# Token sums from one operand, and an earlier first gate in the retention heads

## The edit

VectorE also adds the last square into ACC, and TensorE takes the token sums from ACC alone, with one matmul for a group of 128 tokens in place of two. The second half of the last norm (`end3`) keeps both operands. In the half norms the token sums and the spread of the first half stand one step later, the sums of the second half stand behind the second tile of the opening in place of the first. In the retention heads ScalarE takes the first Silu and the next block of weights ahead of the copies of the head's output, where they stood behind them. In the openings VectorE makes the third tile's low weights one slice sooner.

```diff
@@ last_by_halves
-                    if n == done + 1:
+                    if n == done + 2:
                         half_row_sums(st, 0)
-                    if n == done + 4:
+                    if n == done + 5:
                         half_spread(st, 0)
@@ opening
-                        if m == 0 and h == 0 and kk == 2:
+                        if m == 1 and h == 0 and kk == 2:
                             half_row_sums(branch, 1)
@@ half_row_sums
-                e.wait_ge(*added.at((st, 6, h)))
-                e.wait_ge(*squared.at((st, 7, h)))
+                apart = (st, h) == ("end3", 1)
+                e.wait_ge(*added.at((st, 6 if apart else 7, h)))
                 for tt in (2 * h, 2 * h + 1):
-                    e.matmul(BANK[4][:, tt:tt + 1], ACC[:, ROWS[tt]], ones[:, :], start=True, stop=False)
-                    t = e.matmul(BANK[4][:, tt:tt + 1], SQ[1][:, ROWS[tt]], ones[:, :], start=False, stop=True)
+                    t = e.matmul(BANK[4][:, tt:tt + 1], ACC[:, ROWS[tt]], ones[:, :], start=True, stop=not apart)
+                    if apart:
+                        e.wait_ge(*squared.at((st, 7, h)))
+                        t = e.matmul(BANK[4][:, tt:tt + 1], SQ[1][:, ROWS[tt]], ones[:, :], start=False, stop=True)
@@ row_sums
-                e.wait_ge(*added.at((st, n - 2)))
+                e.wait_ge(*added.at((st, n - 1)))
                 for tt in range(4):
-                    if tt == 0:
-                        e.matmul(BANK[4][:, 0:1], ACC[:, ROWS[0]], ones[:, :], start=True, stop=False)
-                        e.wait_ge(*squared.at((st, n - 1)))
-                    else:
-                        e.matmul(BANK[4][:, tt:tt + 1], ACC[:, ROWS[tt]], ones[:, :], start=True, stop=False)
-                    t = e.matmul(BANK[4][:, tt:tt + 1], SQ[1][:, ROWS[tt]], ones[:, :], start=False, stop=True)
+                    t = e.matmul(BANK[4][:, tt:tt + 1], ACC[:, ROWS[tt]], ones[:, :], start=True, stop=True)
@@ row_sums_of_both
-                e.wait_ge(*squared.at(("gained", 7)))
-                e.wait_ge(*added.at(("gained", 6)))
-                for at, total, last in ((0, ACC, SQ[1]), (4, SUM2, SQ2[1])):
+                e.wait_ge(*added.at(("end1", 7)))
+                e.wait_ge(*added.at(("gained", 7)))
+                for at, total in ((0, ACC), (4, SUM2)):
...
@@ scalar_program, retention heads
                 before("ret_t", 8 * h + 4)
+                ret_silu(e, h, 0)
+                before("ret_t", 8 * h + 5)
                 for et in range(4):
                     e.wait_ge(*matmul.at(("or", h, et)))
...
                     e.activation(OR[:, et, :], BANK[4 + et][:, :], ACT.Copy).then_inc(free_a.did(("or", h, et)))
-                ret_silu(e, h, 0)
-                before("ret_t", 8 * h + 5)
@@ vector_program: behind w_out and ffn1_out
-                if 0 < f < 7:
+                if f:
                     add_square("f1", f)
@@ vector_program: half_adds, branch_end, stream_in
-                for f in tiles[:-1]:
+                for f in (7,) if last else tiles[:-1]:
                     half_add_square(st, f, h, f == tiles[0])
...
                 half_adds(name, st, 0)
+                half_adds(name, st, 0, last=True)
...
                     if k == 2:
                         half_adds(name, branch, 1)
+                        ahead(p.first[to, 2])
                     if k == 3:
-                        ahead(p.first[to, 2])
+                        half_adds(name, branch, 1, last=True)
@@ vector_program, retention heads
-                for f in (1, 2):
+                for f in range(1, 4):
                     add_square(("head", h), f)
```

More of the change, by code:

```diff
@@ L671, in row_sums_of_both @@
                 enter(4, ("sums", "end1"))
-                e.wait_ge(*squared.at(("gained", 7)))
-                e.wait_ge(*added.at(("gained", 6)))
-                for at, total, last in ((0, ACC, SQ[1]), (4, SUM2, SQ2[1])):
+                e.wait_ge(*added.at(("end1", 7)))
+                e.wait_ge(*added.at(("gained", 7)))
+                for at, total in ((0, ACC), (4, SUM2)):
                     for tt in range(4):
-                        column = BANK[4][:, at + tt:at + tt + 1]
-                        e.matmul(column, total[:, ROWS[tt]], ones[:, :], start=True, stop=False)
-                        t = e.matmul(column, last[:, ROWS[tt]], ones[:, :], start=False, stop=True)
+                        t = e.matmul(BANK[4][:, at + tt:at + tt + 1], total[:, ROWS[tt]], ones[:, :], start=True,
+                                     stop=True)
                 t.then_inc(matmul.did(("sums", "end1")))
@@ L1999, in half_add_pair, with half_adds @@
                 e.tensor_tensor(second, second, first, ALU.add).then_inc(added.did((st, q, h)))
-            def half_adds(name, st, h):
+            def half_adds(name, st, h, last=False):
                 tiles = HALVED[K_TILES[name]]
-                for f in tiles[:-1]:
+                for f in (7,) if last else tiles[:-1]:
                     half_add_square(st, f, h, f == tiles[0])
```

## The program it belongs to

```python
def rms_norm_2(x, g):
    xf = x.astype(jnp.float32)
    y = xf * lax.rsqrt(jnp.mean(xf * xf, axis=-1, keepdims=True) + RMS_EPS)
    return (y * g.astype(jnp.float32)).astype(x.dtype)

def retention_mixer(x, w_in, w_out):
    ...
    o = o.transpose(1, 0, 3, 2, 4).reshape(B, S, h, dv)
    o = o * lax.rsqrt(jnp.mean(o * o, axis=-1, keepdims=True) + RMS_EPS)
    o = (o.reshape(B, S, h * dv) * jax.nn.silu(g.astype(jnp.float32))).astype(x.dtype)
    return o @ w_out

def second_block(x, ...):
    h = x
    for layer in range(DEPTH_2):
        ...
        h = h + rms_norm_2(mixed, mix_norm_post[layer])
        normed = rms_norm_2(h, ffn_norm_pre[layer])
        h = h + rms_norm_2(swiglu_ffn(normed, ...), ffn_norm_post[layer])
    return h
```

## The kernel as it stood

| | before |
|---|---|
| median of three runs | 2102.28 us |
| profiled execution, time | 2104.61 us |
| profiled execution, span | 2102.8 us |
| TensorE, matmul busy (share of the span) | 2066.4 us (98%) |
| VectorE busy | 1042.2 us (50%) |
| ScalarE busy | 812.2 us (39%) |
| mean granted TensorE clock | 0.989 |
| chain that ended last | PE 90%, DVE 4%, ACT 2%, issue 1% |

### One profiled run, no edit

One profiled execution on the slowest core, in us unless ns is written; L12 is line 12 of the kernel. 1 busy time (PEld: TensorE's weight loads), 2 busy tenths in 40 slices (PEclk: granted clock), 3 DMA queues, 4 the chain that ended last, 5 costly groups with the idle time before them and its releaser, 6 DMA issues.

```text
span 2102.8 us, 26809 instructions
## 1 busy us (share of the span) xinstructions
PE 2066.4 (98%) x10736; PEld 1728.0 (82%) x10736; DVE 1042.2 (50%) x1812; ACT 812.2 (39%) x1353; POOL 14.3 (1%) x28
## 2 busy tenths in 40 slices
PE   8999999999999999999999999999899999999998
PEld 6788888888877787789988888898788798888887
DVE  6656444434354254344644442367687655444323
ACT  5634333323314333333433322344677653333222
POOL 0000000000000000000000000000000000000000
PEclk9999999999999999999999999999899999999999
DMA  4223233333322232222233333343011022333332
GB/s 158 80 61 107 83 100 91 100 93 93 112 86 71 67 99 65 79 92 91 82 100 100 92 93 101 96 155 114 28 42 41 12 91 81 100 94 97 93 101 68
DMA packets 53547, 184.50 MB, mean 88 GB/s; under 512 B 6010, under 2 KB 8330, under 8 KB 53168
## 3 DMA queue, kind: packets, MB, share of 16 engines
q1 hardware_dynamic: 50976, 171.99, 26.8%
q0 software_dynamic: 2160, 10.63, 1.5%
q10 hardware_dynamic: 288, 0.17, 0.0%
HBM read 180.62 MB, written 2.14 MB: 87 GB/s over the span
## 4 chain that ended last, share of the span: by engine, by line
PE 90%; DVE 4%; ACT 2%; issue 1%; DVEq 0%; ACTq 0%
PE bank L489 68%; PE bank L509 6%; PE bank L649 6%; PE bank L1019 2%; PE bank L883 2%; PE bank L1001 1%; DVE WL L1629 1%; PE bank L873 1%; PE bank L986 1%; PE bank L987 1%; ACT WH L1079 0%; PE bank L686 0%; DVE XT L2059 0%; PE bank L776 0%; PE bank L592 0%
## 5 line engine op out<-in xcount | busy, mean ns | idle before, releaser
L1629 DVE TENSOR_TENSOR WL<-RAW,WH 128x1024 fp32r<-128x1024 f32 (+1 forms) x320 | 384.0, 1204 | 509.9 <-ACT WH L1079 509.2
L489 PE MATMUL bank<-AH,WH 128*128 128x512 f32 x1456 | 573.4, 397 | 2.8 <-DVE T L2248 2.4
L489 PE MATMUL bank<-AL,WH 128*128 128x512 f32 x1456 | 566.7, 393 | 0.0
L489 PE MATMUL bank<-AH,WL 128*128 128x512 f32 x1456 | 565.4, 392 | 0.0
L1079 ACT ACTIVATE WH<-RAW 128x1024 fp32r<-128x1024 f32 (+1 forms) x320 | 331.4, 1041 | 540.2 <-PE bank L489 443.7
L489 PEld LDWEIGHTS bank<-AH,WH 128*128 128x128 f32 x1456 | 275.4, 190 | 60.7 <-DVE T L2248 3.3
L489 PEld LDWEIGHTS bank<-AH,WL 128*128 128x128 f32 x1456 | 275.9, 190 | 58.8
L489 PEld LDWEIGHTS bank<-AL,WH 128*128 128x128 f32 x1456 | 275.8, 190 | 55.8 <-issue 0.7
L1683 DVE TENSOR_TENSOR T<-bank,RS 128x512 f32<-128x512 f32 x156 | 106.2, 686 | 178.6 <-PE bank L489 178.6
L489 PE MATMUL bank<-HH,WH 128*128 128x512 f32 x484 | 188.3, 389 | 0.0
L489 PE MATMUL bank<-HLO,WH 128*128 128x512 f32 x484 | 188.3, 389 | 0.0
(11 more groups left out here) (370 smaller groups left out, 2788.4 us busy)
## 6 DMA issues: line engine op xcount, KB each, us to landing
RAW<-in_ffn_in SPq DMA_DIRECT2D x132, 512.0 KB, 3.6
RAW<-in_ffn_out SPq DMA_DIRECT2D x48, 512.0 KB, 3.5
RAW<-in_ret_t SPq DMA_DIRECT2D x32, 512.0 KB, 3.6
RAW<-in_ffn_out SPq DMA_DIRECT2D x24, 384.0 KB, 3.1
RAW<-in_ret_v SPq DMA_DIRECT2D x16, 512.0 KB, 3.8
RAW<-in_ret_out SPq DMA_DIRECT2D x16, 512.0 KB, 3.6
RAW<-in_w_in_t SPq DMA_DIRECT2D x13, 512.0 KB, 3.7
RAW<-in_nsa_t SPq DMA_DIRECT2D x9, 512.0 KB, 3.6
```

What stands on the lines that cost most here:

```text
L489: t = e.matmul(BANK[b][:, :], wt[:, sl], xx[:, slot(kk) if name == "nsa_out" else kk, :], start=kk == 0 and n == 0, stop=kk == kt - 1 and ...
L1629: e.tensor_tensor(WL[w][:, 0:n], RAW[r][:, 0:n], WH[w][:, 0:n], ALU.subtract).then_inc(w_low.did(v))
```

## On the chip

New time over old: 0.9917, so faster.

The changed kernel takes 2085.07 us (median of four runs, 2083.84 to 2085.94) against 2102.05 us for the kernel before: a ratio of 0.9917, with a 95% interval of 0.9905 to 0.9928. That is 17.0 us less, where 12.0 us were forecast and at most 15.8 us allowed.

What follows compares the result with a forecast made beforehand. TensorE was taken to bound the kernel; 9.3 us of sum matmuls, 2 us of heads' waits and 0.7 us at the openings gave 12.0 us less, so 2090.3 us, between 2086.5 and 2096.0 us 8 times in 10.

Steps and rivals of the forecast that it cites:

- The sums: Token sums in heads, norms and half norms: 42 sum matmuls go at 0.22 us each, 9.3 us less.
- The heads' waits: Retention heads: sums waited 2.3 us for VectorE's additions; with Silu and weights earlier, about 2 us less.
- The openings: Openings waited 1.5 us for low weights; making the third tile's sooner was counted as 0.7 us less.
- The case for a slower kernel: TensorE waits 1.4 us for the last addition at twelve groups of sums: 16.8 us back, 2109.8 us; slower given 0.03.

## Looking back

### Why the prediction had the direction right and the size wrong

**The main cause.** Three things make up the 17.0 us. TensorE issues 42 fewer one-column matmuls, at 0.22 us each, 9.3 us. It no longer stands idle ahead of the retention heads' token sums, 2.9 us. What remains, 4.8 us, is put down to less time at TensorE's lower clock, 1.2 GHz instead of 2.4 GHz: the mean granted clock was 0.9908 over 23 executions of the kernel before and 0.9935 over four of the changed one, close to 6 us of the span. About 3 us of it lay behind the heads' waits, 2.6 to 4.0 us in four comparisons of medians; where the rest lay is not settled. ScalarE's new order in the heads alone, on the old kernel, gained 6.9 us (2102.20 to 2095.34 us); the rest of the change, from there, another 10.3 us (to 2085.07 us).

**The sums, forecast at 9.3 us.** Right. In a head the four matmuls less shorten the sums from 1.77 to 0.81 us, in the double norm (the sums of two norms together) eight less from 3.49 to 1.71 us. When 28 of them were put back, each cost 0.22 us again in the trace.

**The heads' waits, forecast at about 2 us.** The mechanism was right: Silu and weights moved into idle time of ScalarE, and the squares and the new addition came in time. The waits were under-sized. From one matmul's start to the next they measured 1.8 us in head 0 and 0.4 us in each other head, 2.9 us; the 2.3 us of the list of waits begin only at the modelled end of the matmul before. All of it went.

**The openings, forecast at 0.7 us.** Nothing that shows. The 1.5 us of waits for low weights went, but the half norms' sums now wait 0.7 us in two places for the last addition. In the two traces, the three places where a projection opens behind a half norm gained 0.9, 0.8 and 0.9 us, 2.5 us in all, and the twelve sum matmuls fewer there are worth 2.6 us at 0.22 us each. So two terms missed in opposite ways, 0.9 us too little and 0.7 us too much, and nearly cancel.

**The case for a slower kernel**, in which every group of sums waits 1.4 us for a square and an addition, did not come: the longest such wait after the change is 0.4 us. It was priced for twelve groups, 16.8 us; the diff has thirteen, which would make it 18.2 us.

**The step that failed** is the sum itself, "9.3 + 2 + 0.7 = 12.0 us": it counted a wait at its own length and had no term for the clock, and so put it at nothing without a reason. The gain of 17.0 us exceeds the 12.2 us of matmuls and waits by 4.8 us, some 3 us of them behind the heads' waits. The kernel before showed that term. Its profile gives a mean granted clock of 0.989, and the matmul tile behind the sums took 7.87 us in head 0 and 7.17 us in head 2, at clocks of 0.69 and 0.76, against 5.59 us in head 3. That the idle wait is needed for it in the heads, and the one-column matmuls are not enough, is what the runs separated. With the wait removed and the one-column matmuls left, all four tiles took 5.54 or 5.55 us. With the wait filled by ordinary matmuls that compute nothing of use, so that it stayed as long as it was, the kernel before fell from 2102.19 to 2098.72 us and the tiles to 5.54 to 5.57 us. With ScalarE's old order put back on the changed kernel, it took 2093.96 us, 8.9 us more, of which 6.3 us were waits; filling those brought it to 2090.41 us. In the means over all executions, each of these edits moved the loss to the lower clock, one less the mean clock times the span, by 2.6 to 2.9 us, and the time without that loss moved as the waits' lengths alone ask, within 0.2 us.

The Trainium skill, "TensorE: Matmul & The Clock Gate", in its section "A second HAM failure mode: psum-queue depth-cycling", tells of a kernel in which TensorE idles briefly between groups of matmuls often enough for its clock to go back and forth between the half and the full rate, at a loss of throughput. This case's trace agrees in kind: after gaps of 0.4 to 2.6 us ahead of the sums, the tile behind them ran at a clock of 0.69 to 0.76 in some heads, and at 1.00 in all heads once the gaps were gone or filled.

**What stays open.** In which head the clock falls differs from one execution to the next, and each kernel has one trace; the intervals of the ratios are wide, 2.7 to 7.4 us for the new order in the heads and 0.4 to 4.8 us for the filled waits. No run had the waits without one-column matmuls behind them, so whether a wait alone would do is not shown. Nor is it settled where the clock's gain outside the heads lies, or whether the change has a part in it. Behind the double norm, where nothing waits, the clock fell in two of the four traces that have sixteen sum matmuls there (1.6 us) and in none of the four that have eight. The two profiled executions also differ by 2.2 us in the attention stage, whose instructions are the same, with a mean clock of 0.98 before and 0.99 after.

### What to carry to other kernels

Read the granted clock of the stretch behind a wait before pricing the wait: compare the same block of matmuls across the repeats of a loop, and where one takes 7.2 us and another 5.6 us, the wait ahead of it may cost more than its length. A wait of a microsecond on a TensorE that is otherwise saturated can be worth removing with idle time of another engine, here by moving a Silu and a cast of weights, 1.5 us of ScalarE, into a wait of 16 us. Where it can't be removed, try to fill it with matmuls that nobody reads: here the clock stayed at 1.00 in all eight heads' tiles of the two traces with filled waits, and the fill is also a test of whether the clock is what the wait costs. And compare the mean clock of every execution, as one trace does not tell what the median run did: the fastest of six executions had 0.996 where the others had 0.991 to 0.994.

### What the runs showed of the hardware

Adding useless work made a kernel faster: fourteen matmuls of 128x512 in four waits of together 2.9 us took 3.5 us off a median of 2102.2 us, with the ratio's interval at 0.9977 to 0.9998. In head 0 of the kernel before, TensorE stood idle for 1.8 us, ran one-column matmuls for 0.8 us, and the clock then went to its lower level and stayed there long enough to make a tile of 5.5 us take 7.87. Sixteen one-column matmuls in a row, 3.49 us of them, were followed by the lower level in two traces and not in two others; in three of the four, two that fell and one that did not, the instructions there were the same. The order of the instructions alone does not tell whether it falls.
